# Input-projection weights and tokens loaded two feature tiles at a time, with the split's remainder written in place

**Trace summary.** The page is one execution under the profiler, slowest core; times in us unless marked ns, Lnnn a source line. Parts: engine busy times, 40 slices in busy tenths (PEclk is TensorE's granted clock), DMA queues, the critical chain, the costliest instruction groups (busy, mean ns, idle before and its releaser), DMA issues.

```text
span 856.8 us, 8530 instructions; the slowest of 8 cores (849.7 to 856.8 us)
## 1 busy us (share of the span) xinstructions
PE 728.9 (85%) x2886; PEld 521.1 (61%) x2886; DVE 715.5 (84%) x686; ACT 610.8 (71%) x693; POOL 246.8 (29%) x189
## 2 busy tenths in 40 slices
PE   4877887899999899999899999887787787777687
PEld 3555555688777688777687777565464454444354
DVE  5989999978888878887978878979778788888786
ACT  4666667776776867776866776877866687767665
POOL 3656777154041064041072041062300000000310
PEclk9999999988899888899988899999999999999989
DMA  8999999999999999999999999999999999999993
GB/s 267 321 304 315 327 321 336 330 339 332 333 327 340 332 333 326 339 341 315 342 338 326 341 318 337 335 330 334 297 337 331 320 346 319 338 313 341 317 325 125
DMA packets 71868, 276.07 MB, mean 322 GB/s; under 512 B 8784, under 2 KB 13264, under 8 KB 71824
## 3 DMA queue, kind: packets, MB, share of 16 engines
q1 hardware_dynamic: 70672, 275.28, 97.4%
q10 hardware_dynamic: 1152, 0.24, 0.3%
HBM read 274.97 MB, written 0.52 MB: 322 GB/s over the span
## 4 chain that ended last, share of the span: by engine, by line
DMA 60%; DVE 24%; ACT 9%; PE 4%; issue 2%; SPq 0%; ACTq 0%; DVEq 0%
DMA raw_w<-in_w_b 38%; DVE w_lo L587 20%; DMA raw_w<-in_w_out 15%; ACT w_hi L420 8%; DMA raw_w<-in_w_gate 7%; PE ps L770 1%; PE ps L771 1%; DVE aT L591 1%; DVE qs L619 1%; PE ps L855 1%; PE ps L857 1%; PE ps L856 1%; DVE zs L624 0%; DVE over_aT L693 0%; DVE aT L593 0%
## 5 line engine op out<-in xcount | busy, mean ns | idle before, releaser
L587 DVE TENSOR_TENSOR w_lo<-raw_w,w_hi 128x1024 fp32r<-128x1024 f32 (+1 forms) x456 | 630.7, 1408 | 128.2 <-ACT w_hi L420 126.9
L420 ACT ACTIVATE w_hi<-raw_w 128x1024 fp32r<-128x1024 f32 (+1 forms) x456 | 529.0, 1170 | 230.3 <-DMA raw_w<-in_w_b 122.6
L770 PE MATMUL ps<-w_hi,aT 128*128 128x512 f32 x608 | 261.0, 429 | 37.7 <-DVE w_lo L587 30.4
L771 PE MATMUL ps<-w_lo,aT 128*128 128x512 f32 x608 | 250.0, 411 | 0.0
L770 PEld LDWEIGHTS ps<-w_hi,aT 128*128 128x128 f32 x608 | 122.1, 201 | 100.7 <-DVE w_lo L587 69.8
L770 PE MATMUL ps<-w_hi,goS 128*128 128x512 f32 x256 | 113.4, 443 | 42.8 <-DVE w_lo L587 40.0
L780 PE MATMUL ps<-w_hi,aT 128*128 128x512 f32 x256 | 109.6, 428 | 37.3 <-DVE w_lo L587 33.9
L771 PEld LDWEIGHTS ps<-w_lo,aT 128*128 128x128 f32 x608 | 122.4, 201 | 22.2
L782 PE MATMUL ps<-w_hi,aT 128*128 128x512 f32 x256 | 104.3, 407 | 0.0
L781 PE MATMUL ps<-w_lo,aT 128*128 128x512 f32 x256 | 104.1, 406 | 0.0
L770 PEld LDWEIGHTS ps<-w_hi,goS 128*128 128x128 f32 x256 | 48.9, 191 | 90.6 <-DVE w_lo L587 80.1
(11 more groups left out here) (128 smaller groups left out, 509.9 us busy)
## 6 DMA issues: line engine op xcount, KB each, us to landing
raw_w<-in_w_b SPq DMA_DIRECT2D x128, 768.0 KB, 12.5
raw_w<-in_w_a SPq DMA_DIRECT2D x128, 512.0 KB, 12.7
raw_w<-in_w_out SPq DMA_DIRECT2D x128, 512.0 KB, 14.7
raw_w<-in_w_gate SPq DMA_DIRECT2D x60, 512.0 KB, 15.2
S<-in_xT SPq DMA_DIRECT2D x16, 128.0 KB, 14.5
kvs<-in_xT SPq DMA_DIRECT2D x16, 128.0 KB, 14.1
raw_w<-in_w_proj SPq DMA_DIRECT2D x4, 512.0 KB, 15.0
raw_w<-in_w_gate SPq DMA_DIRECT2D x8, 256.0 KB, 12.9
```

Of the source, the lines that this page charges most:

```text
L420: nc.scalar.activation(split(w_hi, u), raw(u), ACT.Copy).then_inc(hi_done, 1)
L587: nc.vector.tensor_tensor(split(w_lo, u), raw(u), split(w_hi, u).bitcast(F32), ALU.subtract).then_inc(lo_done, 1)
L770: nc.tensor.matmul(ps[:, bank, :], stationary, split(w_hi, u, col, N), start=first, stop=False)
L771: return nc.tensor.matmul(ps[:, bank, :], stationary, split(w_lo, u, col, N), start=False, stop=last)
```

**Starting point.**

| what | value |
| --- | --- |
| runs of the kernel before | 855.25, 854.25, 854.0 us (median 854.25) |
| profiled execution: its own time | 858.62 us |
| profiled execution: span of the slowest core (7) | 856.8 us |
| spans of the eight cores | 849.7 to 856.8 us |
| busy of PE, DVE, ACT, POOL on core 7 | 728.9, 715.5, 610.8, 246.8 us |
| moved by DMA on core 7 | 276.07 MB, mean 322 GB/s |

**Task.**

```python
h = rms_norm(x, norm_g)
q, k, v, z = split(h @ w_in)              # w_in: 4096 x 10240
q, k = rms_norm(q) * q_g, rms_norm(k) * k_g    # 32 heads, 8 key/value heads of 128
s = q @ k.T * ATTN_SCALE - slope * |t - s_pos|, masked to |t - s_pos| <= 128
pr = softmax([s, sink])[..., :-1]
x = x + ((pr @ v) * silu(z)) @ w_out      # w_out: 4096 x 4096
gate = sigmoid(rms_norm(x, ple_norm_g) @ w_gate)    # w_gate: 4096 x 4096
out = x + (p @ w_proj) * gate             # w_proj: 256 x 4096
```

**Patch.**

- **Loads in pairs.** `make_loads` groups the a units of tiles 2m and 2m + 1 into one DMA, and the b units likewise; the first pair of the first phase is still loaded one by one. Which feature belongs to which tile changes with it: feature 256m + 2q + i goes to partition q of tile 2m + i, so that the two rows that a partition gets are neighbours in memory. A partition's run in HBM is then 8 KB for an a pair and 12 KB for a b pair, and a DMA is one gapless piece of 1 or 1.5 MB. The arrays in HBM stay as they are.
- **Tokens** likewise: two tiles a DMA, 2 KB runs, four places of two tiles; the first two tiles one by one.
- **Remainders in place.** `w_lo` lies on the same memory as `raw_w`: VectorE writes the remainder over the raw number. The ring is then 15,360 columns, `w_hi` 6,144. A raw place is free when TensorE is done with all units of the load, so SP waits for `unit_done` instead of `lo_done`.
- **g1** has to be reordered to the new features: it is loaded as it was, into `zs`; TensorE picks the even and the odd rows with two matmuls by columns of the identity, and VectorE copies the result from PSUM in two pieces. ScalarE's and VectorE's loops wait for that (`g1_ready`).
- **add_x** writes its columns back in the order of the output: the matmul's output has stride 2 in PSUM.

The attention, the out and gate stages, and the engines' order of units stay.

```diff
-RAW_COLS, W_COLS = 11264, 5120
-X_RING = 8
+RAW_COLS, W_COLS = 15360, 6144
+X_BLOCK = 2
+FIRST_PAIR = 2
+X_PLACES = 4
...
+def make_loads():
+    loads, taken = [], set()
     for u, unit in enumerate(UNITS):
+        if u in taken:
+            continue
+        together = [u]
+        if unit.kind in "ab" and unit.kt % 2 == 0 and (unit.part or unit.kt >= FIRST_PAIR):
+            together.append(u + 2)
+        loads.append(tuple(together))
+        taken |= set(together)
+    return loads
...
+def ring(cols, groups):
+    at, after, held, start = {}, [], [], 0
+    for units in groups:
+        width = sum(UNITS[u].cols for u in units)
+        if start + width > cols:
             start = 0
+        end = start + width
+        under = [h for h in held if h[0] < end and start < h[1]]
+        after.append(max([h[2] + 1 for h in under] + after[-1:], default=0))
+        held = [h for h in held if h not in under] + [(start, end, max(units))]
+        for u in units:
+            at[u] = start
+            start += UNITS[u].cols
     return at, after
...
-RAW_AT, RAW_AFTER = ring(RAW_COLS)
-W_AT, W_AFTER = ring(W_COLS)
+RAW_AT, RAW_AFTER = ring(RAW_COLS, LOADS)
+W_AT, W_AFTER = ring(W_COLS, UNIT_ORDER)
...
-        raw_w = sb("raw_w", [P, RAW_COLS])
-        w_hi, w_lo = sb("w_hi", [P, W_COLS], F32R), sb("w_lo", [P, W_COLS], F32R)
+        raw_w = sb_over("raw_w", RAW_COLS)
+        w_lo, w_hi = sb("w_lo", [P, RAW_COLS], F32R), sb("w_hi", [P, W_COLS], F32R)
...
-            start = W_AT[u] + first
+            start = (W_AT[u] if w is w_hi else RAW_AT[u]) + first
...
-            def source(unit):
-                if unit.kind == "a":
-                    return w_a[unit.part, unit.kt]
-                if unit.kind == "b":
-                    return w_b[unit.part, unit.kt]
+            def source(unit, count):
+                if unit.kind in "ab":
+                    rows = (w_a if unit.kind == "a" else w_b)[unit.part].rearrange("k p c -> (k p) c")
+                    rows = rows.rearrange("(m q i) c -> m q i c", q=P, i=X_BLOCK)
+                    i = unit.kt % X_BLOCK
+                    return rows[unit.kt // X_BLOCK, :, i:i + count]
...
+                    elif kt % X_BLOCK == 0:
+                        if m >= X_PLACES:
+                            sp.wait_ge(x_lo, X_BLOCK * (m - X_PLACES + 1))
+                            sp.wait_ge(x_squared, X_BLOCK * (m - X_PLACES + 1))
+                            sp.wait_ge(x_kept, X_BLOCK * (m - X_PLACES + 1))
+                        sp.dma_start(x_block(m), blocks[m].rearrange("q i s -> q (i s)")).then_inc(x_in[m % X_PLACES], 16)
+                if RAW_AFTER[n] > 0:
+                    sp.wait_ge(unit_done, RAW_AFTER[n])
+                place = raw_w[:, RAW_AT[u]:RAW_AT[u] + len(units) * unit.cols]
+                data = source(unit, len(units))
...
+                sp.dma_start(place, data).then_inc(raw_in[n % RAW_SEMS], 16)
...
-            act.dma_start(g1[:, :], g1T).then_inc(g1_in, 16)
-            act.wait_ge(g1_in, 16)
+            act.dma_start(g1_rows, g1T).then_inc(g1_in, 16)
+            act.wait_ge(g1_ready, 1)
...
-            dve.wait_ge(g1_in, 16)
+            dve.wait_ge(g1_picked, 1)
+            per_block = P // X_BLOCK
+            for s in range(X_BLOCK):
+                last = nc.vector.tensor_copy(
+                    g1[s * per_block:(s + 1) * per_block, :].rearrange("q (m i) -> q m i", i=X_BLOCK),
+                    ps[0:per_block, ATT_A, 0:X_BLOCK * KT].rearrange("q (i m s) -> q m i s", i=X_BLOCK, s=X_BLOCK)[:, :, :, s])
+            last.then_inc(g1_ready, 1)
+            dve.wait_ge(g1_ready, 1)
...
+                    columns = ps[TOP, 4 * part + b, :].rearrange("t (m q i) -> t m i q", q=P, i=X_BLOCK)
                     for k in range(N // P):
-                        nc.tensor.matmul(ps[TOP, 4 * part + b, k * P:(k + 1) * P], xo[:, 16 * part + 4 * b + k, :], ident[:, :],
+                        nc.tensor.matmul(columns[:, k // X_BLOCK, k % X_BLOCK], xo[:, 16 * part + 4 * b + k, :], ident[:, :],
                                          start=False, stop=False)
...
+            for i in range(X_BLOCK):
+                last = nc.tensor.matmul(ps[0:P // X_BLOCK, ATT_A, i * KT:(i + 1) * KT],
+                                        ident[:, :].rearrange("q (t i) -> q i t", i=X_BLOCK)[:, i], g1_rows,
+                                        start=True, stop=True)
+            last.then_inc(g1_picked, 1)
```

More of the change, by code:

```diff
@@ L119 @@
 UNITS, FIRST = make_units()
-def ring(cols):
-    at, after, held, start = [], [], [], 0
+def make_loads():
+    loads, taken = [], set()
     for u, unit in enumerate(UNITS):
-        if start + unit.cols > cols:
-            start = 0
[L128 to L133, removed]
+        if u in taken:
[6 more added lines that the diff above has]
+    return loads
+LOADS = make_loads()
+UNIT_ORDER = [(u,) for u in range(len(UNITS))]
+def ring(cols, groups):
[3 more added lines that the diff above has]
+        if start + width > cols:
+            start = 0
+        end = start + width
[5 more added lines that the diff above has]
+            start += UNITS[u].cols
     return at, after
-RAW_AT, RAW_AFTER = ring(RAW_COLS)
-W_AT, W_AFTER = ring(W_COLS)
-RAW_SEMS = max(u - after for u, after in enumerate(RAW_AFTER)) + 1
+RAW_AT, RAW_AFTER = ring(RAW_COLS, LOADS)
+W_AT, W_AFTER = ring(W_COLS, UNIT_ORDER)
+LOAD_OF = {u: n for n, units in enumerate(LOADS) for u in units}
+RAW_SEMS = max(n - min(LOAD_OF[u] for u in range(after, len(UNITS))) for n, after in enumerate(RAW_AFTER)) + 1
 PIECES = {0: [(0, 0, N, 0), (1, 0, N, N)], 1: [(2, 0, N, 2 * N)],
@@ L196, in encoder_layer, with x_block, x_here @@
         z_low = S[0:OWN, :, :].rearrange("q j s -> q (j s)").rearrange("q (h j d) -> q h j d", h=2, d=HEAD_DIM)
+        def x_block(m):
+            slot = m % X_PLACES
+            return S[:, 2 * slot:2 * slot + 2, :].rearrange("q j s -> q (j s)") if slot < 2 else kvs[:, slot - 2, :]
         def x_st(kt):
-            slot = kt % X_RING
-            return S[:, slot, :] if slot < 4 else kvs[:, (slot - 4) // 2, (slot % 2) * SEQ:(slot % 2 + 1) * SEQ]
+            return x_block(kt // X_BLOCK)[:, kt % X_BLOCK * SEQ:(kt % X_BLOCK + 1) * SEQ]
+        def x_here(engine, kt):
+            m = kt // X_BLOCK
+            if m == 0:
+                engine.wait_ge(x_first[kt], 16)
+            else:
+                engine.wait_ge(x_in[m % X_PLACES], 16 * (m // X_PLACES + (m % X_PLACES > 0)))
         dist = sb("dist", [P, SEQ])
@@ L223, in encoder_layer @@
         hi_done, lo_done, unit_done = sem("hi_done"), sem("lo_done"), sem("unit_done")
[L224 removed]
+        x_first = [sem(f"x_first{k}") for k in range(X_BLOCK)]
+        x_in = [sem(f"x_in{k}") for k in range(X_PLACES)]
         x_hi, x_lo, x_squared, x_kept = sem("x_hi"), sem("x_lo"), sem("x_squared"), sem("x_kept")
         own_squares, sums_ps, ms_ready, r_ready = sem("own_squares"), sem("sums_ps"), sem("ms_ready"), sem("r_ready")
[L227 removed]
+        g1_in, g1_picked, g1_ready = sem("g1_in"), sem("g1_picked"), sem("g1_ready")
+        vec_in, pos_in, p_in = sem("vec_in"), sem("pos_in"), sem("p_in")
         ident_zero, consts, nsink_ready = sem("ident_zero"), sem("consts"), sem("nsink_ready")
```

30 lines of the change are left out of this document (17 added, 13 removed).

**Outcome.** The changed kernel takes 850.86 us (median of 15 runs) where 849.9 was predicted, against 854.73 for the kernel before in the same comparison. The number came out by luck: the step that was to make it brought about a third of its share, and terms that the forecast had put at nothing made up for it, as the stages show.

A forecast was written before the change was run, and what follows sets the result against it. Bounds in turn: DVE, then PE (core 0) or DMA (core 7), then DMA. From 858.62 us, -4.7 for lead and +0.3 for g1 gave 854.2, scaled by 0.995 to 849.9 us; range 838 to 859.

The forecast's parts named there:

- The bound on core 0: Middle phases: PE at 0.81 of its 2.4 GHz clock, busy 110.00 of 110 us, sets the pace, not the loads.
- phases two to four still 381 us there: Sign that the forecast is right: core 0's middle phases keep their length, since faster loads find no idle PE.
- B: Rival: the whole DMA gain arrives in the middle phases, 14.0 us, scaled time 840.2 us; chance 0.23.
- Longer rows: a and b loads of 8 and 12 KB rows: 345.7 GB/s, +3.8%, fitted from the rates of two stages.
- lead alone: Next-stage loads issued ahead by the fourth phase's end grow by 1.5 MB, saving 4.7 us at the end; chance 0.42.
- Late release: Slots given back after PE: lead shrinks by 4.6 us net, cost 0 while under core 0's 6.5 us of queue.
- D: Rival: later slot release by PE starves the load queue, 6 × 2.0 = 12 us, some 862 us; chance 0.14.
- The first phase: Start up to first phase end: 0.3 us for g1's reordering, tokens 0, with late pairs costing at most 2.4 us.
- g1 by way of PE: Start: two matmuls and two copies, 1.1 to 1.9 us, mostly hidden behind ScalarE's 1.46 us wait; cost 0.3 us.
- Strided adds: Token add in the out stage: 64 matmuls of 0.272 us with stride 2; bursts grow, end does not move, cost 0.
- E: Rival: strided token-add matmuls take twice as long, half of 17.4 us reaches the end, 858 us; chance 0.04.
- In-place remainder: DVE's remainders, 2.073 and 1.345 us: change taken as 0; one per cent would be 1.1 us in the first phase.

The follow-up runs named there:

- f0: The kernel before, unchanged, on the chip where the changed kernel was repeated; profiled span 859.3 us, mean of eight cores.
- f3: The changed kernel, unchanged, on the same chip as f0; ratio to the kernel before 0.9976.
- e4: The changed kernel plus 13 unread matmuls of 512 columns at the first phase end, on another chip; 846.0 us, ratio to before 0.9952.
- e1: The changed kernel with each input weight tile loaded singly in gapless rows, on the chip of e4; 851.0 us, ratio to before 0.9996.
- g1: As a run: loads alone on all cores, nothing computed, ten stretches of different row forms; rows with gaps 6 to 8% slower.
- f1: The changed kernel with the first two feature tiles not interleaved, so gapless, on the chip of f0; ratio to before 0.9961.
- e2: The changed kernel with single-tile weight loads out of the interleaved layout, so rows with gaps; 871.0 us, ratio to before 1.0228.
- g4: Loads alone, nothing computed, 8+12 KB and 4+6 KB rows in turn, 8+12 KB first; 8+12 KB moved 0.3% below 4+6 KB.

**Why the prediction was right, and where it was not.**

**The bound on core 0: missed as put.** "On core 0 the middle phases are set by PE at 0.81" holds for the profiled execution, but as a cap over the whole run it did not last: the granted clock of a core changes from run to run, and at 1.00 the same kernel goes no faster than 332 (f0). PE at 110 of 110 did not mean that the loads had room; both bounds stood within 1%. Hence "phases two to four still 381 us there" is wrong: 375.1 on core 0, which gained 14.3 us in all, in part by the clock of 0.99 that this execution was granted, and no longer sets the end. Nor did the clock sink for a whole die, as the prediction weighed against B: from 200 to 250 us after the change cores 0 and 1 had 1.00, cores 2 and 3 0.81. ScalarE's waits for b weights on core 7 did not shrink either: 83.0 us in 74 waits before, 84.8 in 37 after.

**Longer rows: mis-sized.** Forecast 345.7 GB/s, +3.8%. In the kernel: 338.5 against 333.9 (+1.4%), 335.0 against 331.6 (+1.0%, f3 and f0), 340.8 against 335.1 (+1.7%, e4 and e1). The two-point fit took the step between stages for a price of rows; g1 shows 4+6 KB at 333.8 and 4 KB at 335.1 in neighbouring stretches, the shorter rows above. The last stage shows the same: its rows of 4 KB are the same in all kernels, and it moved 327 GB/s in some runs and 331 to 334 in others.

**Worth -4.7 us by lead alone: the failing term.** The ring's lead grew by 0.5 to 0.6 MB (table, bytes by the fourth phase's end), not 1.5: loads that set the pace never fill the ring. That is 1.7 us. In its place the middle phases became shorter, 3.9 and 5.0 us, as in rival B (the whole gain of the loads arrives) at a third of its 14.0; the rest of the 5.1 us after them in the first comparison goes with a last stage at 331.4 GB/s for 327.5, which f3 did not repeat (327.4 beside f0's 327.5).

**Late release: cost 0 was wrong, and D as priced too.** The loss stayed under the 6.5 us of queue except at the phase ends, the first above all, where PE itself stands: SP issued nothing for 9.4 us on core 0 and 12.5 on core 5, which loaded 1.6 MB less, 4.7 us at its rate. How much of that reaches the end is not shown. Cores 4 to 7, with the deep hole, have phases two to four of 372.1 to 374.2 us; cores 0 to 3, without it but at a lower clock in part, 375.1 to 378.0; and e4, without deep holes, gained nothing in the timed runs. So not 6 times 2.0, but one place with a longer stop.

**The first phase: +2.1 and +3.5 us against a forecast of +0.3** with 2.4 as its upper loss. The forecast looked for the loss in late pairs; f1 shows that 2.2 us of it come from the first two tiles, which are read singly out of interleaved rows, so with gaps. The change's own special case was the slow form. What f1 still loses, 1.3 us against f0, is within the 2.4 put down for late pairs, and e1, with single gapless tiles throughout, ends the phase 4.0 us before e4; no run shows the late pairs alone.

**g1 by way of PE: right.** The matmuls took 0.61 us and the copies 0.38, 1.0 in all for the 1.1 to 1.9 put down, and they were done before the weights came.

**Strided adds: right that the end does not move; the bursts did not grow.** At full clock their median is 272 or 273 ns with the stride as without it, on all eight cores of f3; the 303 of core 0 is the clock of 0.81, which gave a median of 306 without the stride in f0. The Trainium skill's "PSUM — Partial Sum Buffer", Specifications, says that a non-contiguous pattern slows matmuls significantly; these rows do not show it, and E's doubling did not come.

**In-place remainder: more than the 0 put down, without a loss that shows.** From 60 to 150, mean of the eight cores, the b form went from 2,138 to 2,221 ns and in f0 and f3 from 2,078 to 2,144, the a form changed by about 1%, down and up: 70 ns a tile, 2.2 us over 32 tiles if DVE alone set the pace. But PE got through 1.0 and 1.5% more matmuls in the stretch (284.5 to 287.5, 281.6 to 285.8). Why the b form became longer is open.

**The sum** came within 1 us by luck, because terms of both signs nearly met: lead short by 3.0, middle phases better by 3.9 to 5.0, start worse by 2 to 3.5. What stays open is why pairs raise the rate in the kernel on nearly every core by 1.0 to 1.7% when loads alone show 0.4 to 1.2; the two ranges overlap. No run separates the row length from the way pairs are issued, half as many loads of twice the size.

**What to carry to other kernels.**

An engine that is busy 110 of 110 at a lowered clock shows one bound; look for a core or a run at full clock before you conclude that the next bound is far off. A price drawn from two stages contains whatever else differs between them, and a stretch of loads alone, in both orders, would have shown it. When tiles are read in pairs to make rows longer, give back slots early enough at every place where the consumer stops, and leave no single tile reading an interleaved layout.

**What the runs showed of the hardware.**

Rows with gaps of their own length moved 302 and 313 GB/s in g1 where gapless ones moved 327 to 335, and in e2 they slowed one core of each two neighbours by some 14 us. Loads sped up by 2 to 4% in the course of half a millisecond, whatever their form (g1 to g4). The kernel before took 851.5 us on one chip and 864.6 on another. The token add's f32 matmuls, which write PSUM with a stride of two elements, had a median of 272 to 273 ns at full clock, as without the stride, and either form 306 at 0.81 (after, f0, f3). The granted clock differed between cores of one die (1.00 and 0.81 from 200 to 250 after the change).
